# A hybrid attention layer on eight cores: weight casts placed later and capped at three under way, store landings in the plan, slot 1 begun with one query block, norms kept away from head ends

## What was changed

- Casts are placed from 80 us on instead of 64, and each waits for the one three before it, so at most three are under way.
- The plan knows when stored keys and values have landed (`landed`): a store of the first 320 us takes 5.0 us in it instead of 2.2, and scores and values of a slot's own keys wait, with other groups placed meanwhile.
- Ahead of slot 1's attention only its first query block is made; its own values, all its keys and the other query blocks move into its own period (`lead_late`).
- No input norm is placed in the 6 us ahead of a head's end. The last step of E0 (adding the two maps) is an item of its own.
- The norm's "variance plus epsilon" moves from GpSimd to VectorE; while no attention runs, ScalarE makes the bf16 copy of an own norm. Planned durations of norm steps are longer. The halo norms come after the memory keys and values in slot 0's tail; memory and two constant loads come later.

```diff
@@ lead_next, lead_late, lead_period
+    out = own[:2] + braid(own[2:], [("v", s, "oth", tt) for tt in range(4)])
+    if s == 1:
+        return out + [("q", s, 0)]
+    return out + [("v", s, "own", tt) for tt in range(4)] + [("k", s, st, hp) for hp in range(4) for st in ("oth", "own")] + [("q", s, hp) for hp in range(3)]
+
+def lead_late(s):
+    out = [("k", s, "oth", 0), ("k", s, "own", 0)] + [("v", s, "own", tt) for tt in range(4)]
+    for hp in range(1, 4):
+        out += [("k", s, "oth", hp), ("k", s, "own", hp)] + [("q", s, hp)] * (hp < 3)
+    return out
...
+    if j == 1:
+        out = lead_late(1) + out
@@ tail, constants
-        out = (lead_ln(0, "halo") + [("uh", g) for g in range(4)] + [("mk", hd) for hd in range(4)]
-               + [("mv", 0), ("mv", 1)])
+        out = ([("mk", hd) for hd in range(4)] + [("mv", 0), ("mv", 1)] + lead_ln(0, "halo")
+               + [("uh", g) for g in range(4)])
-CAST_FROM, CAST_EVERY, CAST_LANDS = 64.0, 6.4, 12.0
+CAST_FROM, CAST_EVERY, CAST_LANDS = 80.0, 6.4, 12.0
+EARLY, KV_LANDS, NCAST = 320.0, 4.0, 3
-MEM_AT = 78.0
+MEM_AT, RSTD, CLEAR = 110.0, 1.4, 6.0
@@ Plan.ready, for a norm
+            if item[1:3] == (0, "halo") and len(self.starts) < 2:
+                at = 1e9
+            if item[1:3] == (1, "oth"):
+                at = max(at, self.end_prologue + 8.0 + LANDS["row"])
+            if self.attention and self.head_ends - CLEAR < self.t:
+                at = 1e9
@@ Plan.store
-        end = self.issue_dma(t, ("st", what), 2.2, 2 if what[0] == "k" else 1)
+        end = self.issue_dma(t, ("st", what), 5.0 if t < EARLY else 2.4, 2 if what[0] == "k" else 1)
@@ Plan.landed, value_time
+    def landed(self, s, what):
+        if s.tiles[0].si < s.j or s.use:
+            return 0.0
+        if what == "k":
+            return max(self.done.get(("st", ("k", s.j, st, s.h // 2)), 1e9) for st in ("own", "oth")) + KV_LANDS
+        return max(self.done.get(("st", ("v", s.j, st, tt)), 1e9) for st in ("own", "oth") for tt in range(4)) + KV_LANDS + 1.0
...
-        at = self.done["p", s.no]
+        at = max(self.done["p", s.no], self.landed(s, "v"))
@@ Plan.run, ahead of a step's scores
+                    while self.t + SLACK < max(self.done["exp", prev.no], self.landed(s, "k")):
+                        self.force = self.landed(s, "k") > 1e8
+                        if not self.urgent() and not self.fill():
+                            self.t += 0.05
@@ a cast, on GpSimd's queue
+            if CASTNO[c] >= NCAST:
+                old = CASTS[CASTNO[c] - NCAST]
+                e.wait_ge(S["cast", old], N["cast", old]["all"])
             e.dma_start(out=dst, in_=src).then_inc(S["cast", c], 16)
@@ a norm, on VectorE instead of GpSimd
+            e.tensor_scalar(out=mv[:, 2:3], in0=mv[:, 1:2], scalar1=LN_EPS if key[0] == "ln" else 4.0 * LN_EPS, scalar2=None,
+                            op0=ALU.add).then_inc(dve, 1)
+            nDVE.mark(("var",) + key)
```

More of the change, by code:

```diff
@@ L147 @@
             "k": 0.6, "v": 0.6, "q": 0.6, "z": 0.6, "mq": 0.6, "u": 0.7, "uh": 0.7, "g": 0.66, "out": 0.6,
[2 rows of a table removed]
-ACT_TIME = {"k": 0.5, "v": 0.5, "q": 0.5, "mq": 0.5, "T": 0.91, "g": 0.585, "ms": 0.57}
[2 rows of a table added]
+ACT_TIME = {"k": 0.5, "v": 0.5, "q": 0.5, "mq": 0.5, "T": 0.91, "g": 0.585, "ms": 0.57, "ln5": 1.05}
 LANDS = {"w": 4.0, "wv": 8.0, "wbr": 4.6, "row": 6.0}
@@ L201, in lead_next @@
     own = lead_ln(s, "own")
-    return (own[:2] + braid(own[2:], [("v", s, "oth", tt) for tt in range(4)])
-            + [("v", s, "own", tt) for tt in range(4)]
-            + [("k", s, st, hp) for hp in range(4) for st in ("oth", "own")] + [("q", s, hp) for hp in range(3)])
+    out = own[:2] + braid(own[2:], [("v", s, "oth", tt) for tt in range(4)])
[7 more added lines that the diff above has]
+    return out
 def lead_period(j):
@@ L297, in overtakes @@
 def overtakes(b, a):
+    if b[0] == "ln" and a[0] in ("k", "q", "v") and a[1] == 1:
+        return True
     if a[0] == b[0] or a[0] not in ("ms", "mo", "msum", "mb", "pmap", "T", "ln", "y", "z"):
@@ L303, in overtakes @@
     if b[0] == "ln":
-        return a[0] in ("ms", "mo", "msum", "mb", "pmap")
+        return a[0] in ("ms", "mo", "msum", "mb", "pmap", "y", "z") or (a[0] in ("k", "q", "v") and a[1] == 1)
     if a[0] == "ln":
@@ L475, in ready @@
                 at = max(at, d["pl"] - 1.0)
+            else:
+                at = max(at, d.get("uhst", 1e9) + 19.0)
         if kind == "pmap":
@@ L640, in finish @@
             a = self.book("dve", rd, ("fin1", s, tt))
-            b = self.book("pool", a + 0.2, ("rstd", "fin", s, tt), 0.95)
+            b = self.book("pool", a + 0.2, ("rstd", "fin", s, tt), RSTD)
             t = self.book("dve", a, ("fin3", s, tt))
@@ L674, in ln @@
         a = self.book("dve", t, ("ln1",) + tile)
-        b = self.book("pool", a + 0.2, ("rstd", "ln") + tile, 0.95)
+        b = self.book("pool", a + 0.2, ("rstd", "ln") + tile, RSTD)
         c = self.book("dve", a, ("ln3",) + tile)
@@ L679, in ln @@
             c = self.book("dve", t, ("ln4",) + tile)
-            end = self.book("dve", max(c, xfree), ("ln5",) + tile)
+            self.by[("ln5",) + tile] = "dve" if self.attention else "act"
+            end = self.book(self.by[("ln5",) + tile], max(c, xfree) + (0.0 if self.attention else 0.18), ("ln5",) + tile)
             self.release("row", tile, self.issue_dma(max(c, end - 0.6), ("hst",) + tile, 3.0))
@@ L734, in ending @@
         t = self.book("dve", self.t + 0.27, ("E0", j, h))
-        d["acc"] = t - DVE_TIME["E0"] + 1.15
+        d["acc"] = t
+        t = self.book("dve", t, ("added", j, h))
         if h % 2:
@@ L787, in fill @@
             return True
-        lead_due = self.lead_w > self.lead_share * self.period_g or not self.rest
+        lead_due = self.force or self.lead_w > self.lead_share * self.period_g or not self.rest
         for which in ((self.lead, self.rest) if lead_due else (self.rest, self.lead)):
@@ L810, in run @@
         self.spent = 0.0
+        self.force = False
         self.act_less = -0.2
@@ L825, in run @@
         tw[LAST] -= sum(weight_of(i) for i in last_products())
-        self.starts = {}
+        self.starts, self.head_ends = {}, 1e9
         prev = None
@@ L849, in run @@
                 if i == 0 or s.h != self.steps[j][i - 1].h:
-                    while self.t < self.done["qdup", j, s.h // 2]:
+                    self.force = True
+                    while self.t < self.done.get(("qdup", j, s.h // 2), 1e9):
+                        assert self.t < 5000.0, self.lead
                         if not self.urgent() and not self.fill():
                             self.t += 0.05
+                    self.force = False
                 if prev is not None:
+                    while self.t + SLACK < max(self.done["exp", prev.no], self.landed(s, "k")):
+                        self.force = self.landed(s, "k") > 1e8
+                        if not self.urgent() and not self.fill():
+                            self.t += 0.05
+                    self.force = False
                     self.t = max(self.t, self.done["exp", prev.no])
+                k = next(n for n in range(i, len(self.steps[j])) if self.steps[j][n].last) - i
+                self.head_ends = self.t + 2.8 * (k + 1) if j < LAST else 1e9
                 self.scores(s)
@@ L858, in run @@
                     while self.t + SLACK < self.value_time(prev):
+                        self.force = self.value_time(prev) > 1e8
                         if not self.urgent() and not self.fill():
-                            break
+                            if not self.force:
+                                break
+                            self.t += 0.05
+                    self.force = False
                     self.values(prev)
@@ L881, in run @@
                         break
+            self.head_ends = 1e9
             self.drain(self.lead)
@@ L909, in place_loads @@
                 free = self.when[ring, "free", old] + 0.3 if old is not None else -50.0
+                if ring == "row" and key[:2] == (1, "oth"):
+                    free = max(free, self.end_prologue + 8.0)
                 want.append((max(free, t - ahead), ("load", ring, key)))
@@ L931, in place_loads @@
             t = [t for t, _, it in self.jobs["dve"] if it == ("pl", j - 1, 3)][0] if j else -20.0
-            want.append((t + 2.0 if j else self.done["uhst"] + 0.5, ("uhs", j)))
+            want.append((t + 2.0 if j else self.done["uhst"] + 14.0, ("uhs", j)))
         for t, item in sorted(want, key=lambda x: x[0]):
@@ L1112, in build @@
     CASTS = P.casts
+    CASTNO = numbered(CASTS)
     for n, k in (("w", NW), ("wv", 2)):
@@ L1119, in build @@
         N["cast", c] = Tally(16)
-    for n in ("gb", "const", "csmall", "csmall2", "mem", "uhst0", "uhst1",
+    for n in ("gb", "gin", "const", "csmall", "csmall2", "mem", "uhst0", "uhst1",
```

(36 more changed lines are left out.)

## The program it belongs to

```python
def hybrid_layer(x, mem, ...):
    proj = jnp.einsum('bsd,de->bse', x, w_in)
    pool_u, pool_z, dq_, dk_, dv_, diff_z, mq_, mem_z, gates = parts
    pooled = causal_multiscale_pool(u)            # trailing means over 2, 4, 8, 16
    o_pool = einsum(pooled, pool_w) * pool_scale * jax.nn.silu(pool_z)
    att = differential_attention(q, k, v, lam)    # causal, ALiBi, two softmaxes a head
    o_diff = rms_norm(att) * (1.0 - lam_init) * jax.nn.silu(diff_z)
    o_mem = memory_cross_attention(mq, mk, mv) * jax.nn.silu(mem_z)
    y = jnp.einsum('bsnc,ncd->bsnd', stack([o_pool, o_diff, o_mem]), w_branch)
    merged = jnp.sum(jax.nn.sigmoid(gates + b_gate) * y, axis=2)
    out = jnp.einsum('bsd,de->bse', merged, w_out)
    return layer_norm(DEEPNORM_ALPHA * x + out, ln_out_g, ln_out_b)

h = layer_norm(x, ln_in_g, ln_in_b)               # x is (4, 8192, 1024) f32
h = hybrid_layer(h, mem, ...)                     # DEPTH = 1, 8 heads of 64
```

## Baseline

| | before |
|---|---|
| time, three runs (us) | 2551.04, 2558.63, 2564.27 |
| the profiled execution: its time; span of its slowest core | 2565.89; 2564.2 |
| spans of the other cores | 2536.9 to 2554.3 |
| TensorE matmuls busy | 2164.6 us, 84% |
| ScalarE busy | 1728.4 us, 67% |
| VectorE busy | 1112.9 us, 43% |
| GpSimd busy | 529.6 us, 21% |
| granted clock, slowest core | 0.937 |

### One profiled run, no edit

The page is one execution under the profiler, slowest core; times in us unless marked ns, Lnnn a source line. Parts: engine busy times, 40 slices in busy tenths (PEclk is TensorE's granted clock), DMA queues, the critical chain, the costliest instruction groups (busy, mean ns, idle before and its releaser), DMA issues.

```text
span 2564.2 us, 65967 instructions; the slowest of 8 cores (2536.9 to 2564.2 us)
## 1 busy us (share of the span) xinstructions
PE 2164.6 (84%) x22232; PEld 1075.3 (42%) x22232; DVE 1112.9 (43%) x1768; ACT 1728.4 (67%) x2080; POOL 529.6 (21%) x536
## 2 busy tenths in 40 slices
PE   3666688899788997899978899988999998998994
PEld 1333344444344443444434444444444444444442
DVE  5372534532565326643274425354453235325314
ACT  1353467577566785677756787856778877887880
POOL 3231213221221112211122112112211112122112
PEclk9788899899899998899998999988999999999996
DMA  8687978787553456544644546444553464454441
GB/s 207 142 203 175 213 157 176 192 184 172 167 165 112 109 140 185 159 122 116 184 140 120 149 123 193 131 110 141 165 170 103 127 182 119 114 155 132 112 137 66
DMA packets 411563, 382.56 MB, mean 149 GB/s; under 512 B 251952, under 2 KB 318896, under 8 KB 405040
## 3 DMA queue, kind: packets, MB, share of 16 engines
q1 hardware_dynamic: 403824, 352.08, 48.6%
q0 software_dynamic: 7424, 26.25, 7.5%
HBM read 336.45 MB, written 83.76 MB: 164 GB/s over the span
## 4 chain that ended last, share of the span: by engine, by line
PE 62%; issue 10%; DVE 10%; DMA 6%; ACT 6%; POOL 5%; SPq 1%; DVEq 0%; POOLq 0%; ACTq 0%
PE ps L1185 37%; PE ps L1258 12%; PE ps L1226 9%; ACT sb_pt L1447 5%; POOL sb_mvr L1836 2%; POOL sb_mvr L1840 2%; DMA vd<-sb_sto 1%; PE ps L1237 1%; DMA hres<-sb_row 1%; DVE sb_stt L1488 1%; DVE sb_stt L1490 1%; DMA sb_vbuf<-vd 1%; PE ps L1280 1%; DVE sb_fb L1749 1%; DMA sb_kbuf<-ktd 1%
## 5 line engine op out<-in xcount | busy, mean ns | idle before, releaser
L1447 ACT ACTIVATE sb_pt<-ps,sb_small 128x1024 bf16<-128x1024 f32 (+3 forms) x1604 | 1461.1, 962 | 547.3 <-PE ps L1226 253.9
L1185 PE MATMUL ps<-sb_xTt,sb_wr 128*128 128x512 bf16 x2592 | 655.8, 385 | 38.4 <-DVE sb_fb L1749 7.4
L1258 PE MATMUL ps<-sb_vbuf,sb_pt 128*128 128x65 bf16 x10580 | 482.1, 197 | 72.7 <-DVE sb_maps L1554 52.4
L1258 PEld LDWEIGHTS ps<-sb_vbuf,sb_pt 128*128 128x128 bf16 x10580 | 387.5, 99 | 237.8 <-issue 234.2
L1226 PE MATMUL ps<-sb_QX,sb_kbuf 32*128 32x512 bf16 (+3 forms) x1600 | 289.3, 356 | 90.4 <-ACT sb_pt L1447 64.1
L1185 PEld LDWEIGHTS ps<-sb_xTt,sb_wr 128*128 128x128 bf16 x2592 | 226.8, 99 | 270.8 <-issue 76.6
L1226 PE MATMUL ps<-sb_QT,sb_kbuf 32*128 32x512 bf16 (+3 forms) x1608 | 288.4, 353 | 40.3 <-ACT sb_pt L1447 35.4
L1757 DVE SCALAR_TENSOR_TENSOR sb_fb<-sb_fb,ps 128x512 f32<-128x512 f32 x192 | 131.8, 687 | 298.3 <-PE ps L1185 228.0
L1185 PE MATMUL ps<-sb_xT,sb_wr 128*128 128x512 bf16 x768 | 206.1, 405 | 8.0 <-DVE sb_zs L1663 3.1
L1185 PE MATMUL ps<-sb_Ot,sb_wbr 128*128 128x512 bf16 x736 | 189.2, 381 | 4.4 <-DVE sb_fb L1749 2.5
L1836 POOL TENSOR_SCALAR sb_mvr<-sb_mvr 128x1 f32<-128x1 f32 x100 | 81.7, 817 | 511.3 <-DVE sb_mvr L1493 511.1
(11 more groups left out here) (126 smaller groups left out, 2283.6 us busy)
## 6 DMA issues: line engine op xcount, KB each, us to landing
sb_wr<-wbf_cb SPq DMA_DIRECT2D x412, 256.0 KB, 3.3
sb_kbuf<-ktd SPq DMA_DIRECT2D x218, 128.0 KB, 3.5
sb_vbuf<-vd SPq DMA_DIRECT2D x218, 128.0 KB, 4.5
sb_wbr<-wbf_br SPq DMA_DIRECT2D x64, 384.0 KB, 3.7
sb_row<-x_own SPq DMA_DIRECT2D x32, 512.0 KB, 6.7
sb_row<-x_oth SPq DMA_DIRECT2D x32, 512.0 KB, 6.4
hres<-sb_row SPq DMA_DIRECT2D x32, 512.0 KB, 4.8
sb_wv<-wbf_out SPq DMA_DIRECT2D x16, 1024.0 KB, 8.3
```

The source lines that it names most:

```text
L1185: ins = e.matmul(bank(k, n), lhsT=pairs[i][0], rhs=pairs[i][1], start=(i == 0), stop=(i == len(pairs) - 1))
L1258: ins = e.matmul(ps[:, a0:a0 + VCOL], lhsT=pt[:, t.kt % 2, c * 512 + qb * 128:c * 512 + (qb + 1) * 128], rhs=vb[:, kv, :], start=(s.first ...
L1447: e.activation(out=pt[:, par, :].rearrange("p (c q) -> p c q", c=2)[:, :, t.lo:t.hi], in_=ps[:, 2 * par * 512:(2 * par + 2) * 512].rearran ...
```

## On the chip

Faster: a run takes 0.85% less time than it did.

The change makes the kernel faster: 2536.5 us (median) against 2560.3 us for the kernel before, a ratio of 0.9915 with a 95% interval of 0.9886 to 0.9945, about 22 us. The first rows are of the profile page of the change, to be held against the table and the slices shown for the kernel before. Where no other core is named, rows of a run are of its slowest core, here core 7; the kernel before's is core 1.

What follows compares the result with a forecast made beforehand. TensorE was taken to set the time in most of the span (84% busy), but to starve in the first two slots. 28 + 15 + 3 - 8 = 38 us off 2558.6 gave 2520 us, range 2486 to 2552.

Steps and rivals of the forecast that it cites:

- 28 us from shorter transfers in the first two slots: First two slots: thinner queues and other matmuls placed over landings save 28 of three transfers' 62.5 us.
- 15 us at head ends: Head ends: with no norm step ahead of VectorE's read of the value banks, 15 of 52.4 us waited are saved.
- 3 us for the variance step: Norms: moving the variance step takes 0.82 us of GpSimd from each of 100, most off the path; 3 us saved.
- 8 us charged against: Slot 1's keys, values and queries compete with its own attention, and later norms hold up transposes: 8 us lost.
- strongest way to the slower side: Slot 1's attention: two key and value round trips of some 20 us each become new waits, giving about 2571 us.

## Review

### Why the prediction was right in its direction and wrong in its main step

**The main cause.** The measured gain (2560.3 to 2536.5 us, ratio 0.9915) needs no more than the norms' part of the change: norm steps kept off head ends, planned durations nearer to what the chip takes, and the variance step moved off GpSimd. That part alone took the kernel from 2561.6 to 2524.2 and 2537.1 us (two runs), while the whole change takes 2536 us. The slot part (casts, landings, slot 1 begun with one query block) alone made it slower, 2572.0 us; in the whole change another piece, a loop that fills waits for the exponential, gives back what the slot part costs. The worths don't add: with that loop already in the kernel before (2549.1 us), the norms' part brings 12 us more (2537.2). The change without its norms' part wasn't run.

**The forecast.** It was 2520 us with a range of 2486 to 2552 and 0.78 for faster by over 0.5%; 2536.5 lies in the range, 22 us below the kernel before instead of 38. That it comes so near is in part luck: the largest term of the sum failed, and gains that weren't in the sum took its place.

**The step that failed: 28 us from shorter transfers in the first two slots.** The prediction took three transfers of 19 to 22 us on the chain of waits as a cost that thinner queues and a better order would nearly halve. They did leave the chain, on which the longest of this stretch is now 15.0 us. But from 200 to 300 us TensorE's matmuls fill 64.4 us after and 64.1 before (slowest cores), and slot 2's attention starts at 419 us in both. Making only one query block ahead of slot 1 let its attention start 20 us earlier (211 us instead of 231), and the work taken out lengthened its own period by as much, with its own shorter transfers of 5 to 11 us on the chain. The slot part alone needs 37 us more than the kernel before for the first 450 us of work (work done is counted with one fixed weight for each group of matmuls, 1941 us in all, so that orders can be compared). The cap on casts and their later start brought no gain: with the casts as before the change takes 2532.8 us, the same within the interval, and slot 2's attention starts at 404 us instead of 419.

What in the slot part costs is only argued, not run: by the plan's own durations, the first 450 us of work end some 35 us later with the slot part than before, close to the measured 37, and taking back slot 1's order, the casts or the waits for landings shortens that by 19, 9 and 7 us. So the delay is likely one of the fixed order itself, and that of slot 1 the largest piece of it.

**The 15 us at head ends: the right mechanism, near the size.** The prediction expected less waiting where a head ends and VectorE has to read the value banks. That wait fell by 24 us (52.4 to 28.7), and keeping norms off head ends alone took the kernel from 2556.6 to 2538.9 us, 18 us (ratio 0.9938), with the wait at 31.4 us.

**The 3 us for the variance step: mis-sized.** Moved alone, the norm's "variance plus epsilon" took the kernel from 2556.6 to 2548.2 us, 8 us (12 by the ratio, 0.9954). The prediction took 0.82 us off each norm and held most of them to be off the path. A norm got shorter by far less, from 2.56 to 2.42 us between the start of its last statistics operation and that of its last step: GpSimd's part fell only from 1700 to 1454 ns, and VectorE, which waited 69.0 us for GpSimd before the change and 43.2 us after, now spends 26.2 us on the step and ahead of it. Over 100 norms that is some 14 us of VectorE's time, of which the kernel gained 8 or more. That speaks against norms mostly off the path: VectorE's order is fixed in the program, so while it waits for GpSimd, what stands behind waits too. This last link is argued, not shown by a run.

**What wasn't foreseen: the planned durations.** The diff raises the plan's times of norm steps, which changes no instruction, only their fixed order. Alone it took the kernel from 2556.6 to 2536.1 us (ratio 0.9924). The plan had reckoned 0.95 us for GpSimd's part of a norm that the trace shows at 1.70 (817 + 883 ns). From the start of a norm's statistics to GpSimd's result it had 2.55 us, with the new durations 3.45, and the trace of the kernel before shows 3.78 (median, core 1). The planned end moved later by 44 us (2363 to 2407) and the measured one earlier by 20, so the plan's length says little. That it is the nearness to the trace that gains, and not simply another order, is not shown: only this one set of durations was tried, the wait for the value banks even rose with it, from 52.4 to 68.9 us, and most of the gain isn't located.

**What also wasn't foreseen: the fill loop and its price at the end.** In a clause on landings the plan was also allowed to place groups while it waits for the exponential, outside its pace. Alone this gives 12 us (2561.6 to 2549.1 us). By work done, 43 us are gained up to the last 90 us of work, and 35 lost there. Within the change it is worth 19 us: without it, the norm part and the slot part together take 2555.2 us, some 24 us more than the norm part alone, and the loop gives most of that back. At the end of the change some 13 attention steps run without a group between them. TensorE stood 1.76 us in each of the first two of them, of 2.75 us each; then the clock fell, and a step takes 2.97 us. The granted clock of 2440 to 2480 us is 0.56, so mostly the lower level of 1.2 GHz. The lower clock costs only these 0.22 us a step; the larger loss is that TensorE is busy for 20.0 us of the 40. The Trainium skill's page "TensorE: Matmul & The Clock Gate", section "HAM oscillation — how this bites in real kernels", tells of a kernel in which repeated waits between short bursts of matmuls bring the clock down again. This trace agrees, though TensorE waits for ScalarE here and for DMA there: the clock was 1.00 from 2400 to 2440 us, with 39.32 us of 40 busy, and fell once the waits came with every step.

**The 8 us charged against.** Slot 1's keys, values and queries made beside its own attention, and norms placed later, were to cost 8 us. Reckoned as 28 gained and 8 lost, the slot part was to bring 20 us; alone it lost 10 (2572.0 us). That is a miss of 30 us. The forecast's own strongest way to the slower side named 2571 us, for two round trips of some 20 us each as new waits for keys and values; that the numbers meet doesn't show the mechanism. With the slot part alone, TensorE's waits from 60 to 480 us for keys, values and query copies are 40.2 us against 32.1 before (core 5 in both), while those for ScalarE's exponential rose from 19.0 to 41.9: the larger piece is steps with nothing placed to fill them. The 38 us forecast less these 30 would be 8; the rest of the measured 22 to 24 us came from what wasn't reckoned: the planned durations, the loop, and more from the variance step. How much came from each can't be said, as their gains overlap (alone 18, 20 and 8 us for the three pieces of the norms' part, together some 31).

### What to carry to other kernels

When the order of instructions is fixed from planned durations, hold each planned duration against its mean in the trace first: correcting them (here 0.95 us for a step of 1.70, and its neighbours) gained 20 us, as much as a new rule of placement did (18 us), and changes no instruction. Long transfers on the chain of an engine that starves early are a sign of the stage's limit, not a sum to be collected: work moved from ahead of a stage into it shows its cost in that stage's length, so compare kernels at equal work done, not at equal time. And whatever lets filler work run ahead of its pace has to be paid where the filler runs out; look at the last stretch before the end as well.

### What the runs showed of the hardware

Adding a constant to a 128x1 tile takes 817 ns on GpSimd, where it stood behind a wait for VectorE, and 154 ns on VectorE. A power of the same size takes GpSimd 883 ns right behind another of its operations and 1454 ns when GpSimd has first waited for VectorE. So of the 817 ns that moved away only 246 were saved on GpSimd itself (1700 to 1454 ns a norm).
